# A hybrid decoder step on one core: new orders of the instruction lists of all five engines

## The chip, the cores and the metric

The kernel runs on one core of one Trainium2 chip. The metric is the device time of one execution in microseconds; the time before is the median of three runs.

## What is computed

One inference step of a one-layer decoder trunk. A prompt of 2048 tokens (with 16 learned meta tokens in front) and 8 sample sequences of 4 tokens go through

```python
h = rmsnorm(x, norm_pre);  c = split(h @ w_in)               # 1024 -> 14 groups of 256 columns, and one of 16
A: gated linear attention, 4 heads of 64, decay log_sigmoid(low_rank(c["a_lr"])) / 16
B: y = c["b_b"] * dwconv3(c["b_c"] * c["b_v"])
C: HGRN2, the same recurrence with decay from c["c_f"], key 1 - f, query silu(c["c_q"])
D: trailing means over 2, 4, 8, 16 tokens minus the token, 64 x 64 map per group
mix = concat(A, B, C, D), each times silu of its own z columns
y = x + rmsnorm(mix @ w_out, norm_post)
```

and the recurrent states of both sets are returned.

## The kernel before, in words

The work is cut into tiles: tile 0 holds the 16 meta tokens and the 32 sample tokens, tiles 1 to 8 (NT = 8) hold 256 prompt tokens each, in two halves of 128. For each tile i, fourteen projections (`proj`, line 861, in two halves of 24 products of 256 columns; `values_proj`, line 879, for the values) go through two PSUM banks in turn, in the order of a list (`fill_order`, line 70); before a projection starts, `fill_wait` (line 853) waits until the projection two places ahead was read. Weights and activations are float16 in a high and a low part, so each projection is three products, high by high, high by low, low by high.

The two recurrences (br = 0 for A, br = 1 for C) need scores inside each half. For tiles 2 to 8 they are made in three steps, `scores(i, br, 1)`, `(i, br, 2)` and `(i, br, LAST)` (line 946). For each, GpSimd (POOL) makes differences (`exponents`) and, after ScalarE (ACT) has taken their exp (`level_exp`), products with query and key (`factors`); TensorE (PE) multiplies 64 by 64 blocks; VectorE (DVE) copies the masked result (`copy_scores`, line 2208). Then come `transpose_keys` (1034), `updates` (1047), `attend` (1062), `recall` (1077, which adds the state times the decayed query; it waits for `query_decay`, line 2271) and `head_sums` (1129). These use 64*64 or 128*64 parts of the array, `low_rank` (898) uses 128*32, and the projections, `transpose_keys`, `log_alpha` (917), the first `head_sums` and `out_product` (1148, the product with w_out of the tile before) the whole 128*128.

The gates of a tile go D, A, B, C, each through ACT and DVE by turns: `gate_in`, `gate_abs`, `gate_log`, `gate_min`, `gate_sigmoid`, `gate`, `mix_hi`, `mix_lo`. The output of the tile before is normalised by `y_norm` (ACT, 1769) and `y_out` (DVE, 2479) in two halves and stored.

From tile 3 on, the normed x of the next tile reaches its transposed place by DMA: per half, `x_norm` (1517) and `x_hi` on ACT, `x_lo` (2122) on DVE, then `turn_upper` (513) and `turn_lower` (518), DMAs that transpose the high and the low part. There is one buffer for x, so `load_x(i, 1)` (483), the load of the second half, waits for `x_lo(i, 0)`. `low_rank(i)` waits for all four turns of tile i. SyncE (SP) issues all DMAs in one order; it waits in front of each.

What sets the order is written out by hand: each engine has one list of steps (SP from line 548, POOL 767, PE 1252, ACT 1824, DVE 2517), with one stretch for tiles 0 and 1, one loop `for i in range(2, NT)` (lines 581, 810, 1359, 1980, 2669) and one stretch for tile NT. Semaphores between the lists count steps, so a list can be reordered as long as each step still waits for what it needs. A half of a step stands as a tuple: `proj(i, "c_q", (0,))`.

Of the kernel before, what the change touches and what calls it, by code (L numbers as in the profile page):

```python
# [193 lines left out]
def program(nc, a, outs):  # L194
    ctx = ExitStack()
    with ctx:
# [285 lines left out]
        def _(sp):  # L482
# [285 lines left out]
        def _(_pool):  # L768
# [8 lines left out]
            key_exponents(0, 1)  # L777
            key_product(0, 0)
            exponents(1, 0, 0)
            exponents(0, 1, LAST)  # L780
            factors(0, 1, LAST)
            exponents(1, 0, 1)
            exponents(1, 0, 2)
            key_product(0, 1)
            factors(1, 0, 0)
            factors(1, 0, 1)
            exponents(1, 0, 3)
            key_exponents(1, 0)
# [6 lines left out]
            key_product(1, 0)  # L795
            exponents(1, 1, 0)
            exponents(1, 1, 1)
            exponents(1, 1, 2)
            factors(1, 1, 0)
            exponents(1, 1, 3)  # L800
            factors(1, 1, 1)
            exponents(1, 1, 4)
            factors(1, 1, 2)
# [27 lines left out]
            key_exponents(NT, 0)  # L831
            exponents(NT, 0, 0)
            factors(NT, 0, 0)
            exponents(NT, 0, 1)
            factors(NT, 0, 1)
            exponents(NT, 0, 2)
            factors(NT, 0, 2)
            exponents(NT, 0, LAST)
            factors(NT, 0, LAST)
            exponents(NT, 1, 0)  # L840
            factors(NT, 1, 0)
            key_product(NT, 0)
            exponents(NT, 1, 1)
            factors(NT, 1, 1)
            exponents(NT, 1, 2)
            exponents(NT, 1, LAST)
            factors(NT, 1, 2)
            factors(NT, 1, LAST)
            key_exponents(NT, 1)
# [403 lines left out]
        def _(_pe):  # L1253
            pe.wait_ge(once["cf32"], 16)
            transpose_x(0, 0)
            low_rank(0)
            transpose_x(1, 0)
# [7 lines left out]
            proj(1, "a_q", (1,))  # L1265
            proj(0, "c_f")
            proj(1, "a_k", (0,))
            proj(1, "a_k", (1,))
            proj(0, "c_q")
            scores(0, 0, LAST)  # L1270
# [3 lines left out]
            transpose_keys(0, 0)  # L1274
            values_proj(0, 0)
            proj(1, "c_q", (0,))
            scores(0, 1, LAST)
            proj(1, "c_q", (1,))
            proj(0, "d_v")
            attend(0, 0)  # L1280
            recall(0, 0, (0,))
            sample_updates(0)
            recall(0, 0, (1,))
            values_proj(1, 0, (0,))
            recall(0, 0, (2,))
            updates(0, 0)
            recall(0, 0, (3,))
            proj(0, "d_z")
            head_sums(0, 0)
            values_proj(1, 0, (1,))  # L1290
            scores(1, 0, 0)
            attend(0, 1)
            pool_product(0)
            recall(0, 1, (0,))
            proj(0, "a_z")
            sample_updates(1)
            scores(1, 0, 1)
            transpose_keys(0, 1)
            recall(0, 1, (1,))
            values_proj(1, 1, (0,))  # L1300
            scores(1, 0, 2)
            proj(0, "c_z")
            recall(0, 1, (2,))
            recall(0, 1, (3,))
            updates(0, 1)
            values_proj(1, 1, (1,))
            scores(1, 0, 3)
            head_sums(0, 1)
            sample_updates(2)
            proj(0, "b_c")  # L1310
# [10 lines left out]
            proj(1, "d_z", (0,))  # L1321
            attend(1, 0)
            updates(1, 0)
            scores(1, 1, 0)
            proj(1, "d_z", (1,))
# [10 lines left out]
            out_small(0)  # L1336
# [3 lines left out]
            out_turn(1)  # L1340
            proj(1, "b_v", (0,))
            proj(1, "b_v", (1,))
            transpose_x(2, 0)
            proj(1, "b_b", (0,))
            scores(1, 1, LAST)
            proj(1, "b_b", (1,))
            proj(1, "b_z", (0,))
            transpose_x(2, 1)
            proj(1, "b_z", (1,))
            low_rank(2)  # L1350
            transpose_keys(1, 1)
            log_alpha(2)
            updates(1, 1)
            proj(1, "c_z", (0,))
            attend(1, 1)
            recall(1, 1)
            proj(1, "c_z", (1,))
            head_sums(1, 1)
            for i in range(2, NT):
# [6 lines left out]
                values_proj(i, 0, (0,))  # L1366
                values_proj(i, 0, (1,))
# [457 lines left out]
        def _(_act):  # L1825
# [154 lines left out]
            for i in range(2, NT):  # L1980
# [53 lines left out]
                if i < NT:  # L2034
                    alpha_log(i + 1)
# [836 lines left out]
```

## Time and profile before

| what | value |
|---|---|
| median of 3 runs | 976.23 us (974.3 to 976.72) |
| span of the profiled execution, its first to its last instruction | 971.9 us |
| TensorE busy in it | 941.3 us (97%) |
| VectorE, ScalarE, GpSimd busy | 609.0, 430.6, 366.4 us |
| granted TensorE clock, mean | 0.996 |

The profiled execution has no time of its own beside its span; the three runs were timed without a profile. Busy times are sums of the instructions' own spans, overlaps counted once. "Idle before" is the time for which an engine stood still ahead of an instruction, with what released it behind the arrow.

### The profile page before, as it was taken

Reading aid. Unit: us, or ns where it says so; the run is one execution under the profiler, and the core shown is the slowest. Engines: PE = TensorE matmul, PEld = TensorE weight load, DVE = VectorE, ACT = ScalarE, POOL = GpSimd, SP = SyncE. Lnnn points to the kernel's source line nnn. Section 1 sums busy time; section 2 is a strip of 40 time slices with the busy share of each in tenths; the row PEclk is TensorE's granted clock in tenths of the full one; section 3 lists DMA queues with packets and bytes.
Section 4 is the critical chain, followed back from the end, with each engine's and each line's share of the span. In section 5 each row is a group of like instructions: output and inputs, shape, how many; then the busy total and the mean of one; then the engine's idle time right before and its main releaser. Section 6 shows DMA issues by size and latency. Waiting matters only on the chain.

```text
span 971.9 us, 24291 instructions
## 1 busy us (share of the span) xinstructions
PE 941.3 (97%) x10428; PEld 708.6 (73%) x10428; DVE 609.0 (63%) x1051; ACT 430.6 (44%) x835; POOL 366.4 (38%) x456
## 2 busy tenths in 40 slices
PE   3999999999999999999999999999999999999997
PEld 3866888766886588766886588857886677857783
DVE  6988886358753774448753675537754576447654
ACT  7966465333552354432642343433643334414423
POOL 1464440376006630267005640268004650067200
PEclk9999999999999999999999999999999999999999
DMA  9900531001310113001310104001220104001101
GB/s 336 383 18 5 183 96 65 1 14 54 69 42 2 44 35 99 1 1 45 79 54 2 44 24 109 2 1 46 66 66 2 45 23 88 1 1 46 66 7 44
DMA packets 41548, 56.08 MB, mean 58 GB/s; under 512 B 27808, under 2 KB 28633, under 8 KB 41433
## 3 DMA queue, kind: packets, MB, share of 16 engines
q1 hardware_dynamic: 41441, 54.53, 18.2%
q8 instruction: 82, 1.34, 0.6%
q14 instruction: 25, 0.20, 0.1%
HBM read 38.46 MB, written 9.86 MB: 50 GB/s over the span
## 4 chain that ended last, share of the span: by engine, by line
PE 69%; DVE 13%; ACT 8%; DMA 4%; issue 3%; POOL 2%; SPq 1%; DVEq 0%; ACTq 0%; POOLq 0%
PE pj L874 33%; PE op L1161 15%; PE pj L893 8%; DVE A L2234 3%; PE sc L964 2%; DVE xres L2127 2%; DMA h<-xres 1%; ACT xres L1534 1%; PE sc L1205 1%; PE op L1205 1%; ACT w_hi L1505 1%; DMA wo_hi<-in_w_units 1%; PE m L1073 1%; DVE wo_lo L2111 1%; PE pj L926 1%
## 5 line engine op out<-in xcount | busy, mean ns | idle before, releaser
L874 PE MATMUL pj<-h,w_hi 128*128 128x256 f16 (+1 forms) x3456 | 382.3, 264 | 0.5 <-ACT VI L1627 0.3
L874 PEld LDWEIGHTS pj<-h,w_hi 128*128 128x128 f16 x3456 | 308.2, 98 | 50.1 <-issue 9.2
L874 PE MATMUL pj<-h,w_lo 128*128 128x256 f16 (+1 forms) x1728 | 208.1, 263 | 0.0
L874 PEld LDWEIGHTS pj<-h,w_lo 128*128 128x128 f16 x1728 | 157.3, 98 | 17.4
L2234 DVE COPY_PREDICATED A<-cu8w,sc 64x384 f32<-64x384 uint8 (+1 forms) x168 | 74.0, 441 | 34.6 <-PE sc L964 31.3
L715 POOL TENSOR_TENSOR G<-B 128x256 f32<-128x256 f32 x17 | 12.2, 720 | 169.5 <-DVE B L2160 159.0
L2224 DVE COPY A<-sc 64x256 f32<-64x256 f32 x28 | 11.8, 421 | 86.6 <-PE sc L964 86.4
L893 PE MATMUL pj<-w_hi,h 128*128 128x512 f16 (+1 forms) x272 | 63.3, 379 | 0.0
L731 POOL TENSOR_TENSOR G<-G,Q 128x256 f32<-128x256 f32 x17 | 14.1, 828 | 113.9 <-ACT K L1485 96.6
L1161 PE MATMUL op<-wo_hi,m_hi 128*128 128x512 f16 x224 | 53.0, 379 | 0.0
L2452 DVE SCALAR_TENSOR_TENSOR X<-X 128x512 f32<-128x512 f32 x32 | 22.1, 692 | 49.2 <-ACT X L1485 46.8
L1161 PE MATMUL op<-wo_hi,m_lo 128*128 128x512 f16 x224 | 52.9, 379 | 0.0
L1161 PE MATMUL op<-wo_lo,m_hi 128*128 128x512 f16 x224 | 52.9, 379 | 0.0
L1485 ACT ACTIVATE X<-pj 128x512 f32<-128x512 f32 x40 | 23.6, 589 | 65.9 <-PE pj L874 57.4
L893 PEld LDWEIGHTS pj<-w_hi,h 128*128 128x128 f16 (+1 forms) x272 | 26.5, 98 | 29.8 <-issue 0.2
L2459 DVE SCALAR_TENSOR_TENSOR X<-X 128x512 f32<-128x512 f32 x32 | 22.7, 709 | 33.6 <-ACT X L1742 33.6
L765 POOL TENSOR_TENSOR K<-K,G 128x512 f32<-128x512 f32 x8 | 10.3, 1290 | 86.3 <-ACT G L1667 86.3
L1161 PEld LDWEIGHTS op<-wo_hi,m_lo 128*128 128x128 f16 x224 | 21.9, 98 | 26.4
L1161 PEld LDWEIGHTS op<-wo_lo,m_hi 128*128 128x128 f16 x224 | 21.9, 98 | 26.4
L653 POOL TENSOR_TENSOR G<-G,Q 128x384 f32<-128x384 f32 (+2 forms) x42 | 35.6, 875 | 14.3 <-ACT G L1640 14.3
L1640 ACT ACTIVATE G<-G 128x768 f32<-128x768 f32 (+1 forms) x28 | 18.0, 684 | 51.0 <-POOL G L642 51.0
L1640 ACT ACTIVATE h<-h 128x768 f32<-128x768 f32 (+1 forms) x28 | 18.4, 679 | 46.7 <-POOL h L642 45.5
(358 smaller groups left out, 1656.3 us busy)
## 6 DMA issues: line engine op xcount, KB each, us to landing
xin<-in_x_prompt SPq DMA_DIRECT2D x16, 512.0 KB, 4.4
wo_hi<-in_w_units SPq DMA_DIRECT2D x16, 512.0 KB, 7.4
xres<-in_x_prompt SPq DMA_DIRECT2D x15, 512.0 KB, 3.6
out_y_prompt<-xres SPq DMA_DIRECT2D x14, 512.0 KB, 2.6
wo_lo<-in_w_units SPq DMA_DIRECT2D x12, 512.0 KB, 7.0
xres<-in_w_out SPq DMA_DIRECT2D x8, 256.0 KB, 3.2
gpost<-in_w_out SPq DMA_DIRECT2D x8, 256.0 KB, 3.0
m_hi<-in_x_prompt SPq DMA_DIRECT2D x1, 512.0 KB, 5.4
```

The lines of the kernel that those rows point to most:

```text
L653: pool.tensor_tensor(v, v, blocks(q_of(i, br), w)[:, :, a_ + 1:4], ALU.mult).then_inc(*give(pool, "gm", i, n + a_ + 1))
L874: m = pe.matmul(b[:, j * T:(j + 1) * T], w[:, k, col + 128 * j:col + 128 * j + 128], h[:, k, :], start=(n == 0 and k == 0), stop=(n == 2 a ...
L893: m = pe.matmul(b[0:C, :], h[:, k, c * CH:c * CH + C], w[:, k, col:col + 2 * GW], start=(n == 0), stop=(n == 23))
L964: m = pe.matmul(half(SC[hh], u)[:, col:col + 96], half(keys, hh)[:, j, 64 * n:64 * n + 64], half(queries, hh)[:, j, 96 * n:96 * n + 96], s ...
L1161: m = pe.matmul(op[0:C, 512 * n:512 * n + 512], x[:, k, c * CH:c * CH + C], w[:, k, 512 * n:512 * n + 512], start=(p == 0 and k == 0), sto ...
L1205: m = pe.matmul(last_bank(c, n), x[:, k, c * CH:c * CH + CH], w[:, k, 512 * n:512 * n + 512], start=(sec == 0 and p == 0 and k == k0), sto ...
L1485: act.activation(out[:, :, 0:T], pair(bank(i, name), T), ACT.Copy, scale=scale).then_inc(*give(act, sem, i, k))
L1640: act.activation(v, v, ACT.Exp, scale=SCALE[br]).then_inc(*give(act, "ge", i, exps_done(i, br, lv) - n))
L2127: dve.scalar_tensor_tensor(x_halves[1], XIN[:, :], rms_of(i, c), x_halves[0], ALU.mult, ALU.subtract).then_inc(*give(dve, "xlo", i, c + 1))
L2234: m = dve.copy_predicated(to[:, :, :, (a_ + 1) * w:4 * w], mk[:, :, cols].unsqueeze(1).broadcast_to([64, 8, 16 // w, (3 - a_) * w]), from_ ...
L2452: dve.scalar_tensor_tensor(e_of(i)[:, :, 0:T], z, -1.0, z, ALU.mult, ALU.max).then_inc(*give(dve, "zab", i, n + 1))
L2459: dve.scalar_tensor_tensor(E, X1[:, :, 0:T], 0.0, E, ALU.min, ALU.subtract).then_inc(*give(dve, "zls", i, n + 1))
```

## The change

Only the lists' orders change; no step is added, removed or altered. The loop for tiles 2 to 7 of each engine:

```diff
 # SP
 for i in range(2, NT + 1):
-    load_res(i - 1, 0)
     if i < NT:
         load_x(i + 1, 0)
+    load_res(i - 1, 0)
     store_y(i - 1, 0)
     load_res(i - 1, 1)
     store_y(i - 1, 1)
...
         turn_lower(i + 1, 0)
+        turn_lower(i + 1, 1)
         turn_upper(i + 1, 1)
-        turn_lower(i + 1, 1)
```

```diff
 # POOL
     exponents(i, 0, 0)
+    key_exponents(i, 0)
+    exponents(i, 0, 1)
     factors(i, 0, 0)
-    exponents(i, 0, 1)
     factors(i, 0, 1)
     exponents(i, 0, 2)
+    exponents(i, 0, LAST)
     factors(i, 0, 2)
-    exponents(i, 0, LAST)
     factors(i, 0, LAST)
-    key_exponents(i, 0)
     exponents(i, 1, 0)
+    exponents(i, 1, 1)
     key_product(i, 0)
-    exponents(i, 1, 1)
     factors(i, 1, 0)
     factors(i, 1, 1)
+    key_exponents(i, 1)
     exponents(i, 1, 2)
+    exponents(i, 1, LAST)
     factors(i, 1, 2)
-    exponents(i, 1, LAST)
     factors(i, 1, LAST)
-    key_exponents(i, 1)
     key_product(i, 1)
```

```diff
 # PE, from the values on
     values_proj(i, 0, (0,))
+    values_proj(i, 1, (0,))
     values_proj(i, 0, (1,))
-    values_proj(i, 1, (0,))
+    scores(i, 0, 1)
     values_proj(i, 1, (1,))
-    scores(i, 0, 1)
     proj(i, "c_q", (0,))
     proj(i, "c_q", (1,))
-    out_product(i - 1, 0, 0)
-    scores(i, 0, 2)
-    out_product(i - 1, 0, 1)
-    scores(i, 0, LAST)
     proj(i, "d_v", (0,))
     proj(i, "d_v", (1,))
+    scores(i, 0, 2)
+    out_product(i - 1, 0, 0)
+    scores(i, 0, LAST)
+    out_product(i - 1, 0, 1)
     transpose_keys(i, 0)
-    out_product(i - 1, 1, 0)
-    out_product(i - 1, 1, 1)
+    proj(i, "d_z", (0,))
     attend(i, 0)
     updates(i, 0)
+    out_product(i - 1, 1, 0)
     scores(i, 1, 1)
+    pool_product(i)
     recall(i, 0)
-    pool_product(i)
-    proj(i, "d_z", (0,))
+    out_product(i - 1, 1, 1)
     proj(i, "d_z", (1,))
+    proj(i, "a_z", (0,))
     scores(i, 1, 2)
     head_sums(i, 0)
-    proj(i, "a_z", (0,))
+    proj(i, "a_z", (1,))
     scores(i, 1, LAST)
     proj(i, "b_c", (0,))
-    proj(i, "a_z", (1,))
+    proj(i, "b_v", (0,))
     proj(i, "b_c", (1,))
     transpose_keys(i, 1)
-    proj(i, "b_v", (0,))
     proj(i, "b_v", (1,))
     updates(i, 1)
     attend(i, 1)
     proj(i, "b_b", (0,))
     proj(i, "b_b", (1,))
     recall(i, 1)
-    low_rank(i + 1)
     proj(i, "b_z", (0,))
-    head_sums(i, 1)
+    low_rank(i + 1)
     proj(i, "b_z", (1,))
+    head_sums(i, 1)
     log_alpha(i + 1)
     proj(i, "c_z", (0,))
     proj(i, "c_z", (1,))
```

```diff
 # ACT, from the first half of the output norm on
     y_norm(i - 1, 0)
     keys_out(i, 0)
-    pooling_values(i)
-    level_exp(i, 1, 1)
     level_exp(i, 1, 2)
+    level_exp(i, 1, LAST)
+    square(i, 0)
     y_norm(i - 1, 1)
-    square(i, 0)
-    level_exp(i, 1, LAST)
     gate_in(i, "D")
+    gate_log(i, "D")
+    key_decays(i, 1)
     inv_rms(i, 0)
-    gate_log(i, "D")
     gate_sigmoid(i, "D")
-    x_norm(i + 1, 0)
-    x_hi(i + 1, 0)
-    key_decays(i, 1)
+    gate_in(i, "A")
     decays(i, 1)
     mix_hi(i, "D")
-    gate_in(i, "A")
     gate_log(i, "A")
+    x_norm(i + 1, 0)
+    x_hi(i + 1, 0)
     gate_sigmoid(i, "A")
+    conv_gate(i)
     keys_out(i, 1)
+    x_norm(i + 1, 1)
     mix_hi(i, "A")
-    conv_gate(i)
-    x_norm(i + 1, 1)
     x_hi(i + 1, 1)
     square(i, 1)
```

```diff
 # DVE, from the last score copy of branch 0 on
     copy_scores(i, 0, LAST)
     query_decay(i, 0)
+    y_out(i - 1, 0)
+    states(i, 0, 0)
     pooling(i)
-    states(i, 0, 0)
+    pool_out(i)
     copy_scores(i, 1, 1)
-    pool_out(i)
-    states(i, 0, 1)
     y_out(i - 1, 1)
+    gate_abs(i, "D")
+    states(i, 0, 1)
     copy_scores(i, 1, 2)
-    gate_abs(i, "D")
     gate_min(i, "D")
+    gate(i, "D")
+    gate_abs(i, "A")
+    mix_lo(i, "D")
+    copy_scores(i, 1, LAST)
     normalise(i, 0)
-    gate(i, "D")
-    copy_scores(i, 1, LAST)
-    gate_abs(i, "A")
     x_lo(i + 1, 0)
-    query_decay(i, 1)
     gate_min(i, "A")
     gate(i, "A")
-    mix_lo(i, "D")
+    convolution(i)
     states(i, 1, 0)
     x_lo(i + 1, 1)
-    convolution(i)
+    query_decay(i, 1)
     conv_out(i)
     states(i, 1, 1)
     mix_lo(i, "A")
```

The stretches for tiles 0 and 1 and for tile NT are reordered in the same manner. Of these, the first steps of ACT and DVE, head_sums(1, 0) on PE, and the last steps of PE:

```diff
 # ACT, tiles 0 and 1
     x_hi(0, 0)
     upper(0)
-    low_rank_out(0)
     upper(1)
     x_hi(1, 0)
+    x_norm(1, 1)
+    low_rank_out(0)
     upper(2)
     upper(3)
-    x_norm(1, 1)
     alpha_log(0)
 # DVE, tiles 0 and 1
     lower(1)
     x_lo(1, 0)
+    x_scale(1, 1)
     lower(2)
     lower(3)
-    x_scale(1, 1)
     alpha_sum(0)
 # PE, tile 1
+    proj(1, "a_z", (0,))
+    proj(1, "a_z", (1,))
     recall(1, 0)
-    proj(1, "a_z", (0,))
     scores(1, 1, 1)
-    proj(1, "a_z", (1,))
     proj(1, "b_c", (0,))
+    proj(1, "b_c", (1,))
     scores(1, 1, 2)
     head_sums(1, 0)
-    proj(1, "b_c", (1,))
 # PE, end of tile NT
-    out_section(1, 0)
-    out_section(0, 1)
     out_section(1, 1)
+    out_section(1, 0)
     out_section(2, 0)
+    out_section(2, 1)
     out_section(3, 0)
-    out_section(2, 1)
     out_section(3, 1)
```

## Rows read from the trace of the kernel before

**Rows 1.** The page, busy time of each engine

```profile
PE 941.3 (97%) x10428; PEld 708.6 (73%) x10428; DVE 609.0 (63%) x1051; ACT 430.6 (44%) x835; POOL 366.4 (38%) x456
```

**Rows 2.** Table by stage: length, busy of each engine, granted clock, DMA share, GB/s

```profile
93.90:100.30 6.40, 6.40 (x120) 4.33 (x120) 4.27 (x14) 1.80 (x8) 0.00 (x0) 0.52 0.43 113
500.80:611.40 110.60, 110.38 (x1154) 82.61 (x1153) 65.89 (x113) 45.58 (x85) 42.96 (x54) 1.00 0.14 39
834.20:966.40 132.20, 130.88 (x1226) 92.20 (x1223) 75.26 (x123) 44.98 (x87) 44.60 (x54) 1.00 0.08 26
```

**Rows 3.** TensorE's groups by form: busy us, mean ns, idle before and its releaser

```profile
L1138 PE MATMUL m<-X,cf 128*128 128x256 f32 x40 | 11.0, 399 | 0.9 <-DVE S L2292 0.9
L913 PE MATMUL pj<-h,w_lr 128*32 128x256 f16 x128 | 6.6, 274 | 3.3 <-DMA h<-xres 3.1 <-ACT gpost L1485 0.2
```

**Rows 4.** TensorE's timeline in tile 4: start us, length us, instructions

```profile
412.36 1.89 PE L893 MATMUL pj<-w_lo,h 128*128 128x512 f16 x8
414.08 1.89 PE L893 MATMUL pj<-w_hi,h 128*128 128x512 f16 x8
415.90 0.46 PE L1001 MATMUL sc<-G 64*64 64x64 f32 x16
...
416.96 1.92 PE L874 MATMUL pj<-h,w_hi 128*128 128x256 f16 x16
...
419.59 1.91 PE L874 MATMUL pj<-h,w_hi 128*128 128x256 f16 x16
...
454.65 1.92 PE L874 MATMUL pj<-h,w_hi 128*128 128x256 f16 x16
...
486.12 1.09 PE L1100 MATMUL m<-Q,S 64*64 64x128 f32 x16
487.78 0.82 PE L913 MATMUL pj<-h,w_lr 128*32 128x256 f16 x16 [0.56 <-DMA h<-xres]
```

**Rows 5.** ACT's timeline: x_norm in tile 5, y_norm in tile 8

```profile
590.90 1.06 ACT L1534 ACTIVATE xres<-xin 128x1024 bf16<-128x1024 f32 x1
...
905.83 1.02 ACT L1779 ACTIVATE X<-op 128x1024 bf16<-128x1024 f32 x1 [5.81 <-PE op L1161]
```

**Rows 6.** DVE's timeline: y_out and x_lo in tile 5, y_out in tile 8

```profile
570.37 1.28 DVE L2484 SCALAR_TENSOR_TENSOR op<-op,sy,gpost 128x1024 f32<-128x1024 f32 x1
...
584.96 1.28 DVE L2127 SCALAR_TENSOR_TENSOR xres<-xin,sx,xres 128x1024 f16<-128x1024 f32 x1
...
593.82 1.28 DVE L2127 SCALAR_TENSOR_TENSOR xres<-xin,sx,xres 128x1024 f16<-128x1024 f32 x1 [2.23 <-ACT xres L1545]
...
907.54 1.29 DVE L2484 SCALAR_TENSOR_TENSOR op<-op,sy,gpost 128x1024 f32<-128x1024 f32 x1 [4.01 <-ACT sy L1785]
```

**Rows 7.** SyncE's timeline in tile 5: the load, two turns, the next load

```profile
586.26 0.33 SPq L497 DMA_DIRECT2D xin<-in_x_prompt  x1
...
593.86 1.23 SPq L516 DMA_TRANSPOSE h<-xres  x1
595.14 1.32 SPq L520 DMA_TRANSPOSE h<-xres  x1
598.41 0.33 SPq L510 DMA_DIRECT2D xres<-in_x_prompt  x1
```

**Rows 8.** DMA issues: KB each, median us to landing

```profile
xin<-in_x_prompt SPq DMA_DIRECT2D x16, 512.0 KB, 4.4
```

**Rows 9.** TensorE's timeline in tiles 0 and 1

```profile
18.95 1.97 PE L942 MATMUL op<-cf,m_hi 128*128 128x128 f32 x8 [5.94 <-DVE m_hi L2120]
...
93.90 0.75 PE L1234 MATMUL pj<-cf,xres 128*16 128x128 f32 x4 [1.79 <-DVE xres L2411]
```

**Rows 10.** TensorE's timeline in tile 8

```profile
870.35 0.89 PE L964 MATMUL sc<-G 64*64 64x96 f32 x32 [0.94 <-POOL G L657]
...
892.73 0.46 PE L1001 MATMUL sc<-h 64*64 64x64 f32 x16 [0.35 <-POOL G L657]
```

More of the change, by code:

```diff
@@ L1321, in _ @@
             proj(1, "d_z", (0,))
+            proj(1, "d_z", (1,))
             attend(1, 0)
@@ L1340, in _ @@
             out_turn(1)
+            proj(1, "b_v", (1,))
             proj(1, "b_v", (0,))
-            proj(1, "b_v", (1,))
+            scores(1, 1, LAST)
             transpose_x(2, 0)
             proj(1, "b_b", (0,))
-            scores(1, 1, LAST)
+            attend(1, 1)
+            transpose_keys(1, 1)
             proj(1, "b_b", (1,))
             proj(1, "b_z", (0,))
+            updates(1, 1)
             transpose_x(2, 1)
+            recall(1, 1)
             proj(1, "b_z", (1,))
             low_rank(2)
-            transpose_keys(1, 1)
+            head_sums(1, 1)
             log_alpha(2)
-            updates(1, 1)
             proj(1, "c_z", (0,))
-            attend(1, 1)
-            recall(1, 1)
             proj(1, "c_z", (1,))
-            head_sums(1, 1)
             for i in range(2, NT):
@@ L1402, in _ @@
                 attend(i, 1)
-                if i < NT:
-                    transpose_x(i + 1, 1)
                 proj(i, "b_b", (0,))
+                transpose_x(i + 1, 0)
+                transpose_x(i + 1, 1)
                 proj(i, "b_b", (1,))
                 recall(i, 1)
-                if i < NT:
-                    low_rank(i + 1)
-                else:
-                    tails_out(i)
                 proj(i, "b_z", (0,))
+                low_rank(i + 1)
+                proj(i, "b_z", (1,))
                 head_sums(i, 1)
-                proj(i, "b_z", (1,))
-                if i < NT:
-                    log_alpha(i + 1)
-                else:
-                    out_section(0, 0)
-                    out_section(0, 1)
+                log_alpha(i + 1)
                 proj(i, "c_z", (0,))
@@ L1884, in _ @@
             sample_values(0)
-            upper(26)
+            keys_out(0, 0)
             pooling_values(0)
+            sample_values(1)
+            level_exp(1, 0, 1)
+            square(0, 0)
             decays(0, 1)
-            sample_values(1)
-            square(0, 0)
-            forget_key(1)
             gate_in(0, "D")
-            level_exp(1, 0, 1)
+            level_exp(1, 0, 2)
             inv_rms(0, 0)
             gate_log(0, "D")
-            query_log(1)
+            upper(25)
@@ L1909, in _ @@
+            mix_hi(0, "A")
+            gate_in(0, "C")
+            upper(27)
+            gate_log(0, "C")
+            level_exp(1, 0, 4)
             square(0, 1)
-            level_exp(1, 0, 4)
-            gate_in(0, "C")
             inv_rms(0, 1)
-            gate_log(0, "C")
+            values_out(1, 1)
+            gate_sigmoid(0, "C")
+            conv_gate(0)
+            forget_key(1)
             query_sigmoid(1)
-            mix_hi(0, "A")
-            gate_sigmoid(0, "C")
-            values_out(1, 1)
@@ L1921, in _ @@
             gate_in(0, "B")
+            mix_hi(0, "C")
             tails_store(0)
             gate_log(0, "B")
-            mix_hi(0, "C")
             gate_sigmoid(0, "B")
             mix_hi(0, "B")
+            decays(1, 0)
+            key_decays(1, 0)
+            level_exp(1, 1, 0)
             w_out_upper(0)
@@ L1929, in _ @@
             pooling_values(1)
-            level_exp(1, 1, 0)
-            keys_out(1, 0)
             w_out_upper(2)
@@ L2562, in _ @@
             lower(20)
+            lower(21)
+            forget_sum(1)
             query_silu(0)
-            forget_in(1)
-            copy_scores(0, 0, LAST)
-            lower(21)
             lower(22)
-            query_decay(0, 0)
             lower(23)
-            forget_sum(1)
             query_in(1)
+            states(0, 0, 0)
             pooling(0)
+            lower(24)
             copy_scores(0, 1, LAST)
+            gate_abs(0, "D")
+            normalise(0, 0)
+            sample_decay(0)
@@ L2587, in _ @@
+            lower(25)
             gate_abs(0, "A")
             copy_scores(1, 0, 1)
+            gate_min(0, "A")
             sample_add(1)
-            gate_min(0, "A")
+            gate(0, "A")
+            lower(26)
+            mix_lo(0, "D")
+            gate_abs(0, "C")
+            states(0, 1, 0)
+            lower(27)
             query_min(1)
-            gate(0, "A")
             copy_scores(1, 0, 2)
+            gate_min(0, "C")
             sample_decay(1)
-            states(0, 1, 0)
@@ L2728, in _ @@
             copy_scores(NT, 0, LAST)
+            query_decay(NT, 0)
             y_out(NT - 1, 0)
-            query_decay(NT, 0)
-            pooling(NT)
             states(NT, 0, 0)
             copy_scores(NT, 1, 1)
+            pooling(NT)
+            pool_out(NT)
             y_out(NT - 1, 1)
+            states(NT, 0, 1)
             gate_abs(NT, "D")
-            pool_out(NT)
-            states(NT, 0, 1)
             copy_scores(NT, 1, 2)
@@ L2749, in _ @@
             conv_out(NT)
+            query_decay(NT, 1)
             states(NT, 1, 0)
-            states(NT, 1, 1)
             mix_lo(NT, "A")
             gate_abs(NT, "B")
+            states(NT, 1, 1)
             gate_min(NT, "B")
```

375 lines of the change are left out of this document (180 added, 195 removed).

## The prediction

> **What bounds the kernel now.** I read the page first: TensorE is busy for 941.3 of the 971.9 us span [rows 1], so the question is only what it does in that time and where it stands still. The table by stage then gives one steady tile (110.6 us, of which 110.38 busy) and the last tile (132.2 us, 130.88 busy) [rows 2]: six steady tiles are two thirds of the span, and in them the kernel is bound by the order of TensorE's own instructions. The view of TensorE's groups shows what it still waits for: the low-rank product, 3.1 us in all six tiles, always for the DMA that turns the next tile's h; and in the first tiles 0.9 us at a whole head_sums [rows 3]. Last, the timeline of one steady tile shows what a step costs: eight 512-wide products take 1.72 us (412.36 to 414.08), but 1.82 when a 64*64 step follows (414.08 to 415.90), so the way into small products costs 0.10 us; half a projection takes 2.63 us (416.96 to 419.59) [rows 4]. A profiled span of 971.9 stands beside a median of 976.23 over three runs; I make the sum on the span's rows and put the difference on the median. About 0.3% (2.9 us) is what a measurement can tell from no change.
>
> **The change, part by part. Changes of tiling.** The steady loop's PE list has nine stretches of split products before (the three scores of branch 0; attend, updates, score, recall and pooling in one; two more scores; updates with attend; recall with low_rank; the last head_sums). After it has eleven: out_product(i-1,1,0) now stands between updates(i,0) and scores(i,1,1), and half a b_z between recall(i,1) and low_rank. Each cut adds one way in, 0.10 us [rows 4]. Its way out was there already where the two neighbours have different tilings (128*64 and 64*64, 64*64 and 128*32), so I take 0.10 and keep 0 and 0.20 as ends. Two per tile: +0.2, six tiles: **+1.2 us** (0 to 2.4). The last tile gains one stretch and the first two lose one: nothing. No product is added or removed anywhere. The Trainium skill, TensorEngine Tiling (Array Packing), Key Properties, says that changing the tiling mode drains TensorE. By that rule every cut pays at both ends, which with the row's price is the upper end, 2.4 us, and no run here separates the two.
>
> **The wait that goes.** low_rank(i+1) waits for the turned h: 0.56 us at 487.78 [rows 4], 3.1 us over six tiles [rows 3]. In the new list half a b_z (2.63 us) comes before it, which is more than the mean wait of 0.51. Had nothing else moved, **-3.1 us**.
>
> **The wait that comes.** The DVE list now runs convolution, states, x_lo(i+1,1), and only then query_decay(i,1); before, query_decay stood ahead of all these. recall(i,1) on TensorE waits for query_decay(i,1) (semaphore qt), so TensorE now stands behind x_lo(i+1,1), which stands behind a DMA load. The chain starts at the end of out_product(i-1,1,1), which the change moves behind recall(i,0), and each link has a row:
> y_norm to y_out is 1.71 us on ACT (905.83 [rows 5] to 907.54 [rows 6]), and the ACT step square before it delays it by some 0.25. From the start of y_out to the end of x_lo(i+1,0) DVE took 570.37 to 586.24, 15.9 us [rows 6]; the new order puts mix_lo D and one states step in between (0.7 and 0.5) and makes gate_abs A wait for ACT ahead of the score copy instead of behind it (0.7), so 17.8. The load of the second half of x is issued by SyncE as x_lo(i+1,0) ends (586.26 [rows 7]); ACT starts on it 4.64 later (590.90 [rows 5]; the median landing is 4.4 [rows 8]); x_lo(i+1,1) starts 2.92 after that (593.82 [rows 6]). mix_hi A now stands between, 0.55, x_lo itself takes 1.28, query_decay 0.69. Sum: 0.25 + 1.71 + 17.8 + 4.64 + 2.92 + 0.55 + 1.28 + 0.69 = 29.8 us.
> TensorE on its side: from the end of out_product to recall(i,1) it has the same steps as before between 454.65 and 486.12 [rows 4], 31.47 us, less one half projection that now stands elsewhere (2.63): 28.8. So recall waits 1.0 us, less the 0.25 by which TensorE itself is late on the same links (head_sums(i,0) behind states(i,0,1), updates(i,1) behind keys_out(i,1), both of which come out within 0.2 us of their turn): 0.75. Landings of 4.0 and 5.1 would make it 0.25 or 1.4.
> low_rank then waits too: SyncE now issues turn_lower(i+1,1) ahead of turn_upper(i+1,1), so the second turn starts 1.28 later (593.86 to 595.14), and h is ready 3.27 after that (598.41, where the next load in the queue was released) [rows 7]: 4.55 us after x_lo, against 0.7 + 1.0 (recall) + 2.7 (half b_z) = 4.4 for TensorE. That leaves 0.15. New waits in a tile: 0.25 + 0.75 + 0.15 = 1.15 us, six times **+6.9 us** (0.5 to 1.8 a tile: +3 to +11). out_product(i-1,1,0) waits for y_out(i-1,0), and half a d_z with attend and updates is what covers it; I make it even and cost it at nothing; without that cover it is a few tenths a tile. load_res now goes behind load_x(i+1,0), whose condition was met a tile earlier: nothing. The POOL list moves key_exponents(i,1) behind scores(i,1,1), with some 3 us left before scores(i,1,2): nothing.
>
> **Start and last tile.** transpose_x(1,1) waited 5.94 us (18.95 [rows 9]); x_norm(1,1) and x_scale(1,1) move ahead of two weight conversions, so it comes some 2.5 us sooner, but the first projection still needs the fourth lower(3) on DVE, and log_alpha(1) still needs low_rank_out(1), behind the same nine conversions on ACT plus one level_exp: 0 (-1 to +1). Between 26 and 130 us TensorE waits some 4 us, the largest 1.79 at tails_out(0) [rows 9], and head_sums(1,0) 0.9 [rows 3]. The latter now has two half projections more ahead of it and goes; tails_out(0) still follows b_v(0) at the same distance and waits for the same convolution, so it stays. I take **-1.3** (-5 to +3). In the last tile scores(8,0,2) waited 0.94 and scores(8,1,1) 0.35 [rows 10]; four-block exponents now run ahead of the copies, and both have several us in hand: -1.3. Against it, out_section(3,0) is followed at once by out_section(3,1), so the first half's norm ends closer to the second half's: +0.5 (0 to 1). Sum of the last tile **-0.8**.
>
> **Sum:** +1.2 - 3.1 + 6.9 - 1.3 - 0.8 = +2.9, taken as +3: 976.23 + 3 = 979.2 us.
>
> **The rivals.** (A) The forecast: recall(i,1) waits instead of low_rank. For it speaks that each link has a duration that hardly varies; against it, that a chain of a dozen links is summed and only its last microsecond counts. Own range 977 to 985. Chance 0.44.
> (B) No measurable change: the loads land as early as the shortest and the new waits come to about 0.5 a tile, what they replace. Then 1.2 - 3.1 + 3 - 1.3 - 0.8 = -1: 975. Chance 0.28.
> (C) Faster: query_decay is in time, since the gates' steps overlap more than I let them, so low_rank's wait goes and nothing comes: 1.2 - 3.1 - 1.3 - 0.8 = -4: 972; with tails_out(0) in time as well, another 1.8 and the slow clock behind it: 968. For it: TensorE's cover misses by 1 us of 29. Chance 0.20.
> (D) Much slower: after the 1.79 us wait at 93.90 the granted clock stood at 0.52 for 6.4 us (the lower of its two levels, 1.2 instead of 2.4 GHz) [rows 2, 9], so a wait there cost its length and about 3 us more. If the new wait at recall falls long enough to do the same in two or three tiles, 6 to 10 us come on top of (A): 986 to 990. It decides at a landing well over 5 us. Chance 0.08.
> That the change does not do what its few words say is part of (A): counted from the list, the changes of tiling grow by twelve.
>
> **How the numbers follow.** 979.2 is (A). The range 971 to 986 takes in (B), most of (C) and the edge of (D). Slower by over 0.3%: about three fifths of (A), all of (D), and a little for unknown waits in the first tiles: 0.42. Faster by over 0.3%: (C) and a part of (B): 0.26. Within: 0.32.
>
> **What would show it.** Right: in TensorE's groups, idle time before recall(i,1) (line 1100) put down to DVE's query_decay, 0.3 to 1.4 us in each steady tile; low_rank's wait for the DMA nearly gone; a steady tile of about 111.3 us instead of 110.6; no waits at scores in the last tile. Wrong: recall without idle time, or a steady tile at or under 110.6.

## The result, and the profile after

The changed kernel takes 979.65 us (median of 4 runs) against 975.26 us for the kernel before on the same chip: 1.006 times, 95% interval 1.0048 to 1.0073. The profiled execution of the kernel after has a time of its own of 979.52 us and a span of 977.7, against 971.9 before. By the starts of log_alpha(3), log_alpha(8) and the last product on TensorE, the two spans, and those of two experiments told below (f1: the changed kernel's order with instruction loads moved; g3: the order of before with the last tile of after, and instruction loads moved), divide so (us):

| stretch | before | after | f1 | g3 |
|---|---|---|---|---|
| start to log_alpha(3) | 272.89 | 275.62 | 275.26 | 272.67 |
| five steady tiles, to log_alpha(8) | 555.10 | 559.43 | 554.33 | 553.25 |
| to the last product | 138.00 | 136.57 | 136.58 | 136.55 |
| behind it | 5.93 | 6.09 | 6.10 | 6.09 |
| span | 971.9 | 977.7 | 972.3 | 968.5 |

After minus before: +2.7, +4.3, -1.4, +0.2. The table by stage of the kernel after, against [rows 2] (same columns): the stretch behind tails_out(0), one steady tile and the last tile.

```profile
98.20:104.60 6.40, 6.40 (x123) 4.65 (x124) 5.32 (x15) 2.30 (x9) 2.53 (x4) 0.58 0.43 147
505.22:617.63 112.41, 110.65 (x1155) 82.79 (x1153) 67.89 (x113) 45.45 (x85) 45.19 (x54) 1.00 0.15 39
841.26:972.03 130.77, 130.74 (x1226) 92.11 (x1223) 69.16 (x120) 43.97 (x86) 43.57 (x54) 1.00 0.07 23
```

A steady tile is 112.41 us instead of 110.60, and 1.5 of the 1.8 us more is standstill (1.76 against 0.22). The last tile stands still for 0.03 us instead of 1.3: the waits at scores [rows 10] are gone, and that part of the change works. TensorE's groups of the kernel after, against [rows 3], say who waits:

```profile
L1100 PE MATMUL m<-Q,S 64*64 64x128 f32 x256 | 17.2, 273 | 0.7 <-DVE Q L2270 0.7
...
L1138 PE MATMUL m<-X,cf 128*128 128x256 f32 x40 | 10.9, 396 | 1.8 <-issue 1.8
L913 PE MATMUL pj<-h,w_lr 128*32 128x256 f16 x128 | 6.6, 274 | 4.6 <-DMA h<-xres 3.9 <-issue 0.7
```

recall (L1100) waits for query_decay as forecast, but only 0.7 us in all, in two tiles. low_rank (L913) waits 4.6 us, more than the 3.3 of before, although half a projection now stands in front of it. Tile 5 of the kernel after on TensorE, against [rows 4]:

```profile
602.40 1.09 PE L1100 MATMUL m<-Q,S 64*64 64x128 f32 x16 [0.26 <-DVE Q L2270]
603.43 1.92 PE L874 MATMUL pj<-h,w_hi 128*128 128x256 f16 x16
605.18 1.04 PE L874 MATMUL pj<-h,w_lo 128*128 128x256 f16 x8
607.41 0.81 PE L913 MATMUL pj<-h,w_lr 128*32 128x256 f16 x16 [1.19 <-DMA h<-xres]
```

And SyncE's queue in the same tile, against [rows 7]: the second turn_lower ends the first row (the row holds both), then come turn_upper, the next load and load_res, which waits for the turns' landing.

```profile
593.32 9.68 SPq L520 DMA_TRANSPOSE h<-xres  x2
603.10 1.27 SPq L516 DMA_TRANSPOSE h<-xres  x1
604.42 1.49 SPq L497 DMA_DIRECT2D xin<-in_x_prompt  x1
607.37 0.33 SPq L510 DMA_DIRECT2D xres<-in_x_prompt  x1
```

From the last turn's issue to the release it is 4.27 us (603.10 to 607.37), where [rows 7] have 3.27 (595.14 to 598.41). That one microsecond, which three of the six steady tiles show (those whose low_rank waits 1.2 to 1.5 us, at 495, 607 and 720 us), is what the experiments had to explain.

### The profile page after: what moved, and what is told of

Read it like the earlier page. It is cut to its first block, busy times and chain, and to the rows that moved or that the text cites. A ratio compares the mean times of both kernels' runs of the same rounds, so it can differ in the third digit from the quotient of the medians.

```text
span 977.7 us, 24291 instructions
## 1 busy us (share of the span) xinstructions
PE 945.5 (97%) x10428; PEld 710.7 (73%) x10428; DVE 612.8 (63%) x1051; ACT 429.1 (44%) x835; POOL 371.7 (38%) x456
## 4 chain that ended last, share of the span: by engine, by line
PE 78%; DVE 8%; ACT 5%; DMA 4%; POOL 2%; issue 1%; SPq 1%; DVEq 0%; ACTq 0%; POOLq 0%
PE pj L874 42%; PE op L1161 13%; PE pj L893 9%; PE sc L964 2%; DMA xin<-in_x_prompt 1%; DMA h<-xres 1%; PE m L1073 1%; PE op L1205 1%; PE m L1100 1%; PE pj L926 1%; PE sc L1024 1%; DMA xres<-in_w_out 1%; DMA wo_hi<-in_w_units 1%; PE sc L1205 1%; DVE A L2227 1%
## 5 line engine op out<-in xcount | busy, mean ns | idle before, releaser
L874 PEld LDWEIGHTS pj<-h,w_hi 128*128 128x128 f16 x3456 | 311.6, 99 | 49.8 <-issue 6.9
L893 PE MATMUL pj<-w_hi,h 128*128 128x512 f16 (+1 forms) x272 | 65.5, 385 | 0.0
L2445 DVE SCALAR_TENSOR_TENSOR X<-X 128x512 f32<-128x512 f32 x32 | 26.0, 811 | 57.4 <-ACT X L1482 55.4
L2477 DVE SCALAR_TENSOR_TENSOR op<-op,sy,gpost 128x1024 f32<-128x1024 f32 (+1 forms) x15 | 19.4, 1291 | 35.1 <-ACT sy L1782 35.1
L653 POOL TENSOR_TENSOR G<-G,Q 128x384 f32<-128x384 f32 (+2 forms) x42 | 39.8, 975 | 0.0
L1776 ACT ACTIVATE X<-op 128x1024 bf16<-128x1024 f32 (+1 forms) x15 | 15.3, 1023 | 48.5 <-PE op L1161 46.6
L1161 PEld LDWEIGHTS op<-wo_hi,m_hi 128*128 128x128 f16 x224 | 19.9, 97 | 22.8 <-issue 1.2
```

The costliest lines, as they stand in the source:

```text
L653: pool.tensor_tensor(v, v, blocks(q_of(i, br), w)[:, :, a_ + 1:4], ALU.mult).then_inc(*give(pool, "gm", i, n + a_ + 1))
L874: m = pe.matmul(b[:, j * T:(j + 1) * T], w[:, k, col + 128 * j:col + 128 * j + 128], h[:, k, :], start=(n == 0 and k == 0), stop=(n == 2 a ...
L893: m = pe.matmul(b[0:C, :], h[:, k, c * CH:c * CH + C], w[:, k, col:col + 2 * GW], start=(n == 0), stop=(n == 23))
L1161: m = pe.matmul(op[0:C, 512 * n:512 * n + 512], x[:, k, c * CH:c * CH + C], w[:, k, 512 * n:512 * n + 512], start=(p == 0 and k == 0), sto ...
L1776: act.activation(junk[0:C, :], op[0:C, :], ACT.Square, scale=OS, accum_out=sy[0:C, c:c + 1]).then_inc(*give(act, "ss", i, c + 1))
L2445: dve.scalar_tensor_tensor(e_of(i)[:, :, 0:T], z, -1.0, z, ALU.mult, ALU.max).then_inc(*give(dve, "zab", i, n + 1))
```

## The experiments

**First group: which edit of the loop makes h late, and a doubt about the first tile.** Theory L blamed the load that now starts beside the last turn; theory T the order of the two turns.

e1, the load back behind load_res:

```diff
-                if i < NT:
-                    load_x(i + 1, 0)
                 load_res(i - 1, 0)
+                if i < NT:
+                    load_x(i + 1, 0)
```

> The changed kernel with one edit on SyncE: the reload of the residual, load_res(i-1,0), is issued ahead of load_x(i+1,0) again, so that the next 512 KB load stands behind the landing of the turns and not beside it. Theory L (the load that the change lets go 1.3 us behind the last turn slows that turn): the last turn lands about 3.3 us after its issue instead of 4.25, h is ready about 1 us sooner, low_rank's wait in the tiles with i+1 from 5 to 7 falls from 1.2 to 1.5 us to 0.2 to 0.5, and the run is 3 to 4 us below the changed kernel, about 976 us, 1.002 of the kernel before. Theory T (the order of the two turns alone makes h late, the load lies beside them at no cost): no wait changes, 979.5 us, 1.006.

Measured: 978.41 us, 1.0042 (1.0026 to 1.0058) of the kernel before. low_rank's wait did not shrink:

```profile
L913 PE MATMUL pj<-h,w_lr 128*32 128x256 f16 x128 | 6.6, 274 | 5.0 <-DMA h<-xres 4.2 <-issue 0.8
```

L falls. The last turn takes 4.66 us here (603.06 to 607.72) with no load beside it.

e2, the turns' order back:

```diff
-                    turn_lower(i + 1, 1)
                     turn_upper(i + 1, 1)
+                    turn_lower(i + 1, 1)
```

> The changed kernel with one edit on SyncE: turn_upper(i+1,1) is issued ahead of turn_lower(i+1,1) again. Theory T: h is ready about 1.2 us sooner, so low_rank's wait falls from 1.2 to 1.5 us to 0 to 0.3 in each of the late tiles, 4 us below the changed kernel, 975.5 us, 1.002 of the kernel before or less. Theory L: the same 1.2 us as long as the load stays beside the last turn, as the turn then starts sooner; L and T differ in the time from the last turn's issue to the release of load_res, 4.2 us by L (as in the changed kernel), 3.3 by T. By either, the waits at recall (0.3 to 0.5 us in two tiles) and at head_sums (0.3) stay.

Measured: 974.21 us, 1.0003 (0.9991 to 1.0015), as T had it. low_rank's wait is nearly gone:

```profile
L913 PE MATMUL pj<-h,w_lr 128*32 128x256 f16 x128 | 6.6, 274 | 0.3 <-DMA h<-xres 0.3
```

But T explains 1.28 us of issue, which the forecast had already counted, and not why the last turn itself took 3.4 us here, in the tile at 602 us, and 4.3 to 4.7 in the same tile of the other two. In two later tiles of e2 it took 4.9 and 4.2 us as well (708.55 to 713.42 and 819.52 to 823.71), and low_rank waited 0.33 us in the first and not at all in the second: with the turns in the order of before and half a b_z ahead of low_rank there is room for a slow turn.

e3, both of these and `query_decay(i, 1)` back to its place behind `x_lo(i + 1, 0)`:

> The changed kernel with three edits in the steady loop: both pairs on SyncE as before (load_res ahead of load_x, turn_upper ahead of turn_lower), and query_decay(i,1) on VectorE back to its place right behind x_lo(i+1,0). If the whole chain x_lo, query_decay, turns is what the steady tiles lost, low_rank and recall wait for nothing, a steady tile is 110.6 busy plus 0.3 at head_sums, 110.9 us, against 112.4, and the run is 5 to 6 us below the changed kernel: 974 us, 0.999 of the kernel before. If VectorE is full in that stretch, query_decay ahead of x_lo(i+1,1) makes h 0.7 us later, and of the 1.2 us at low_rank only a part goes: 976 to 977, 1.002.

Measured: 974.45 us, 1.0003 (0.9989 to 1.0017). recall and low_rank wait for nothing, and every steady tile is 111.1 to 111.2 us, but not 110.9: updates (L1058) now waits 0.26 us per tile for keys_out on ScalarE.

```profile
L913 PE MATMUL pj<-h,w_lr 128*32 128x256 f16 x128 | 7.3, 292 | 0.0
L1058 PE MATMUL m<-VI,G 128*64 128x64 f32 x128 | 5.5, 228 | 1.6 <-ACT G L1672 1.6
```

e4, one edit in TensorE's list of the first tiles, where the change had put the small products of four steps in a row:

```diff
             updates(0, 0)
+            values_proj(1, 0, (0,))
             recall(0, 0, (2,))
             recall(0, 0, (1,))
-            values_proj(1, 0, (0,))
```

> The changed kernel with one edit in the first tile: half of the values' projection of tile 1, values_proj(1,0,(0,)), stands ahead of two of the four recall steps of tile 0 again, instead of behind all of them, so that small products no longer stand in one row of 2.8 us on TensorE. In the changed kernel the granted clock fell to the lower level right behind that row (0.50 to 0.54 from 65 to 68 us) though TensorE had not waited, and 12 products of 512 columns took 4.66 us there against 2.93 in the kernel before. Theory R (the row of small products is what lets the clock fall): the clock stays at 1.00 there, 1.6 us gained, 978 us, 1.0045 of the kernel before. Theory W (the clock falls there for the waits of the first 27 us, or by chance): it stays low in the same stretch, 979.5 us, 1.006.

e4 measured: 976.94 us, 1.0030 (1.0019 to 1.0041), below both cases; in the place that theory R named, the clock no longer falls. The table by stage of the kernel after, TensorE alone, shows the two falls of the clock that the kernel before did not have:

```profile
26.72:33.00 6.28, 6.28 (x38) 0.73 0.90 317
65.00:69.00 4.00, 4.00 (x13) 0.57 0.00 0
```

and of e4 around the second place:

```profile
60.00:70.00 10.00, 10.00 (x164) 1.00 0.01 3
```

**What the DMA rows show.** The view of DMA traffic cuts a stretch into 40 slices; each digit is the busy share of the 16 DMA engines in tenths. Here are 4.2 us of the kernel before around the two last turns of the tile at 598 us (low_rank's wait: 0.15 us):

```profile
DMA  0399999999999649999999999951000000000000
```

And 4.4 us of the kernel before at the one tile in which low_rank waited 1.68 us (821 us):

```profile
DMA  3999999999989699999990000000000000699980
GB/s 65 212 228 214 221 209 205 219 195 184 203 173 224 135 216 202 214 198 135 42 9 0 0 0 0 0 0 5 9 7 12 9 9 9 128 277 298 286 164 0
...
q8 instruction: 1, 0.02, 2.3%
```

And 4.2 us of the kernel after, at 603 us:

```profile
DMA  2999999999999389999997000000000049999914
...
q8 instruction: 1, 0.02, 1.9%
```

The same two turns run in one piece in the first stretch, and in the other two with a hole of well over a microsecond, in which only 5 to 12 GB/s move, before the last quarter of them lands. In both stretches with a hole, and not in the first, one packet of the instruction queue (q8, 16 KB) passed: 1.9% of 16 engines over 4.2 us is 1.3 us of one engine. The page of the kernel after counts 82 such packets:

```profile
q8 instruction: 82, 1.34, 0.6%
```

Over TensorE's 20856 instructions (10428 products, as many weight loads) that is one per 254. The Trainium skill, Runtime: NRT & Kernel Launch, Instruction fetch mechanics, says that an engine's instructions are fetched in blocks of 16 KiB, 256 instructions, on a DMA queue of its own, and that crossing a block is mostly hidden; size and spacing agree with the trace, but for a turn that shares the DMA engines with such a block the stretches above show no hiding. In the kernel after, such a packet lies in or just ahead of the last turns of four of the six steady tiles (and one of another queue in a fifth); in the kernel before in one; in e2 the turns start 1.2 us earlier against TensorE's own steps, and in two tiles the packet comes just as they end, while in the two with the slow turn above it falls into them. A steady tile holds 1152 products and as many weight loads, 2304 instructions, so at one packet per 254 that is an estimated 9.07 packets a tile: a packet stands at nearly the same place in each of several neighbouring tiles, and the hits come in rows. So theory I: when an instruction block is fetched against a turn is what moved.

**Second group: the packets moved, the order kept.** A row of tiny products in a wait at the start shifts TensorE's instruction count and leaves every engine's order as it is. f1, in the changed kernel (f2 has the same with 56, behind log_alpha(0), in the kernel before):

```diff
+        def filler(n, name):
+            b = bank(0, name)
+            for _ in range(n):
+                pe.matmul(b[0:2 * RANK, 0:4], w_lr[:, 0, :], w_lr[:, 0, 0:4], start=True, stop=True)
...
             low_rank(0)
+            filler(80, "la")
             log_alpha(0)
```

> The changed kernel, every engine's order as it is, with 80 tiny products (32 columns of weights, 4 of data, written to a bank that log_alpha(0) overwrites) put on TensorE in its wait ahead of log_alpha(0). They add some 160 instructions with their weight loads, 2.4 us or less, in a wait of 2.96 us, and so move the moments at which the trace shows a 16 KB packet of the instruction queue (one per some 256 instructions of TensorE) against everything behind. Theory I (a turn that such a packet falls into takes 1.0 to 1.3 us more, and this is what made low_rank wait): the packets now fall 6 us ahead of the second pair of turns in the tiles of 490, 603 and 715 us, the 2048 packets of a pair take 2.8 us there instead of 3.8 to 4.1, low_rank's waits of 1.20, 1.19, 1.47 become 0 to 0.4, one such wait may come in the tile of 380 us; 3 us below the changed kernel, 1.003 of the kernel before. Theory T (the order of the two turns makes the second one slow): all waits as they are, 1.006.

Measured: 972.64 us, 0.9990 (0.9981 to 1.0000), better than the 1.003 expected by theory I. The rows of f1: a steady tile, TensorE's groups (by form) of low_rank, the DMA slices of 4.2 us around the last turns at 602 us, with their median time to landing.

```profile
498.21:609.04 110.83, 110.52 (x1154) 82.70 (x1153) 67.83 (x112) 45.47 (x85) 45.17 (x54) 1.00 0.14 39
```

```profile
L913 PE MATMUL pj<-h,w_lr 128*32 128x256 f16 x128 | 6.6, 274 | 0.7 <-issue 0.7
```

```profile
DMA  2999999999996589999999999692939498987987
...
h<-xres SPq DMA_TRANSPOSE x2, 3.2
```

No hole (the traffic behind slice 26 is the next loads), no wait at low_rank but one of 0.66 us in the first steady tile, where a packet of another instruction queue passed, and none at recall. The tile shown falls from 112.4 to 110.83, and the five steady tiles from 559.43 to 554.33, with the change's order of turns, loads and query_decay untouched. Against T this decides: the order did not make the turn slow. By e2 and f1 together the wait of low_rank in the changed list needs both, a turn that is issued 1.28 us late and a packet that falls into it.

> The kernel before, every engine's order as it is, with 56 such products (112 instructions with their weight loads) behind log_alpha(0), in a wait of 5.9 us. Theory I: the 16 KB instruction packets now fall into the second pair of turns in four or five of the six steady tiles instead of in one (817.7), so a pair takes 3.6 to 4.2 us there instead of 2.8, low_rank waits 1.2 to 1.6 us in each of these instead of 0.2 to 0.56, and not 1.68 at 821: 4 us slower, 978 us, 1.004 of the kernel before, with nothing moved. Theory T, or that these packets do no harm: same time, 1.000, and the waits as they were.

f2 measured: 974.35 us, 1.0008 (0.9996 to 1.0020); the expectation was wrong in number. The packet fell into the turns of two tiles, not of four or five, low_rank waited 1.08 and 1.30 us there and 0.17 to 0.18 in the other four (821 us among them, 1.68 before): where it fell it cost what theory I says, but where it would fall was badly foreseen.

**Two repairs that failed.** f3 took the last tile's lists into the kernel before and moved low_rank alone:

```diff
                 recall(i, 1)
+                proj(i, "b_z", (0,))
                 if i < NT:
                     low_rank(i + 1)
                 else:
                     tails_out(i)
-                proj(i, "b_z", (0,))
                 head_sums(i, 1)
```

> The kernel before with two parts of the change alone: in the steady loop low_rank(i+1) behind the first half of b_z instead of ahead of it (head_sums(i,1) then follows it, so no stretch of split products is cut), and the last tile's lists on all engines as in the changed kernel. By the traces of both kernels: low_rank's six waits (3.0 us in all, 1.68 of them where an instruction packet fell into the turn) go, the last tile is 1.3 us shorter, no new wait: 4 us faster, 970 us, 0.996. If the wait moves to the next one in line instead (head_sums(i,1) or log_alpha(i+1) behind low_rank_out on ScalarE), only the last tile's part is left: 972.6, 0.9987.

Measured: 975.72 us, 1.0022 (1.0011 to 1.0033). low_rank waits for nothing and the last tile is 1.3 us shorter, as expected; but b_z itself now waits 1.04 to 1.24 us in each tile for its PSUM bank, which the convolution's last step on VectorE has to free:

```profile
601.27 0.94 PE L874 MATMUL pj<-h,w_hi 128*128 128x256 f16 x7 [1.04 <-DVE X L2430]
```

Both cases expected were wrong: the next wait was one in front of low_rank, not behind it.

f4 is the changed kernel with the edits of e2 and e4 and, on VectorE:

```diff
+                states(i, 0, 1)
                 y_out(i - 1, 1)
                 gate_abs(i, "D")
-                states(i, 0, 1)
```

> The changed kernel with three repairs: turn_upper(i+1,1) ahead of turn_lower(i+1,1); states(i,0,1) on VectorE ahead of y_out(i-1,1) and gate_abs(i,D), so that head_sums(i,0) does not wait 0.31 us in each tile; in the first tile values_proj(1,0,(0,)) between the recall steps. If the three add up: 4.1 (turns, as the run with that edit alone showed in the loop) + 1.9 + 1 to 2 us below the changed kernel, 971.5 us, 0.9975 of the kernel before. If states ahead delays y_out and with it x_lo and the turns, low_rank or recall waits 0.3 to 0.5 more in each tile and the 1.9 are not seen: 973.5, 0.9995.

f4 measured: 978.39 us, 1.0043 (1.0027 to 1.0060; its profiled execution was its shortest, 974.9 span). head_sums no longer waits, but updates does, 0.92 us in each tile, for keys_out on ScalarE, the same wait as in e3 and longer. keys_out stands in ScalarE's list behind a step of gate A that waits for VectorE; that states, put ahead of the gates there, is what makes it late is argued, and no run separates it.

```profile
593.56 0.69 PE L1058 MATMUL m<-VI,G 128*64 128x64 f32 x16 [0.92 <-ACT G L1672]
```

**Third group: a control, the mirror, and two versions to keep.** g4 is f1 with 128 fillers instead of 80; g2 the kernel before with 36; g1 is f1 with the edit of e4; g3 the kernel before with the last tile of after and 84 fillers.

> Control of f1: the changed kernel with 128 tiny products in the same place instead of 80, some 256 instructions with their weight loads, which is about one whole distance between two 16 KB instruction packets. They take 3.7 us, some 0.7 more than the wait they stand in. Theory I: the packets fall where they fell in the changed kernel, so low_rank waits 1.2 to 1.5 us again in three or four steady tiles and the run stands at 1.006 to 1.007 of the kernel before. If it was the tiny products themselves that helped f1 (TensorE kept busy in a wait, the first tiles' timing), this kernel is as fast as f1, 0.999.

g4 measured: 978.91 us, 1.0043 (1.0027 to 1.0059). It lies below the 1.006 to 1.007 expected, but with the count shifted by about a whole block the waits are back, and the five steady tiles take 559.15 us (559.43 in the kernel after, 554.33 in f1), so the fillers as such did not help f1. The waits are not at their old places: low_rank waits for the turns in two tiles, not in three, and part of the wait moved to recall (L1105 here), where packets fell beside the tile's first two turns and the load of x between them.

```profile
L1105 PE MATMUL m<-Q,S 64*64 64x128 f32 x256 | 17.2, 273 | 2.4 <-DVE Q L2276 2.4
...
L913 PE MATMUL pj<-h,w_lr 128*32 128x256 f16 x128 | 6.8, 281 | 2.4 <-DMA h<-xres 2.0 <-issue 0.2
```

> The kernel before, every order as it is, with 36 tiny products (72 instructions) behind log_alpha(0). Read between the kernel before (packet 4.5 to 7.6 us behind the start of the pair of turns in five tiles, 1.4 in the last) and f2 (1.3 behind it to 3.5 ahead of it), the packets should fall into the pair in about four tiles, those of 376 to 709 us. Theory I: low_rank waits 1.0 to 1.5 us in these and 0.2 in the others: 2 to 4 us slower, 1.002 to 1.004, with nothing moved. Rival: 1.000.

g2 measured: 975.28 us, 1.0012 (1.0004 to 1.0021), below the range expected. The packet fell into the turns of three tiles (380, 491 and 603 us), and low_rank waited 1.67, 1.16 and 1.35 us there, 4.7 in all, with nothing moved; the DMA slices of the first show the hole again. The wait at 821 us was gone.

```profile
L913 PE MATMUL pj<-h,w_lr 128*32 128x256 f16 x128 | 6.7, 278 | 4.7 <-DMA h<-xres 4.7
```

```profile
DMA  0699999999996399999999999800000000000450
...
q8 instruction: 1, 0.02, 1.4%
```

> f1 (the changed kernel with 80 tiny products, no packet in a pair of turns) and, in the first tile, values_proj(1,0,(0,)) between the recall steps, so that small products stand in no row of 2.8 us. Theory R: no fall of the granted clock between 60 and 70 us; it cost 1.6 us there in the changed kernel: 971 us, 0.9975 of the kernel before. If the falls of the clock only move to another place of the first 130 us: 972.6, 0.999, as f1.

g1 measured: 971.17 us, 0.9966 (0.9953 to 0.9979), clock 1.00 from 60 to 70 us. One packet still fell beside a tile's first two turns and the load between them (813.87), and recall waited 1.31 us there.

> The kernel before with the last tile's lists of the changed kernel alone, and 84 tiny products behind log_alpha(0), to move the instruction packets ahead of every pair of turns. Last tile 1.3 us shorter (as in f3), low_rank waits 0.2 us in all six steady tiles, without the 1.68 at 821: 2.8 us less than the kernel before, 970.7 us, 0.997. If a packet falls into the pairs all the same, 1 us back for each.

g3 measured: 972.46 us, 0.9978 (0.9967 to 0.9990), close to the 0.997 expected. All six steady tiles wait alike (low_rank 0.15 to 0.23 us, the group's 1.0 us by the DMA):

```profile
L913 PE MATMUL pj<-h,w_lr 128*32 128x256 f16 x128 | 6.5, 274 | 1.2 <-DMA h<-xres 1.0 <-ACT gpost L1491 0.2
```

```profile
492.00:602.66 110.66, 110.43 (x1155) 82.63 (x1153) 65.92 (x112) 45.62 (x84) 42.96 (x54) 1.00 0.14 39
```

g1 and g3 both beat the kernel before, by 0.3% and 0.2%, and the kernel after.

## Why the prediction was right in its number and wrong in its steps

The forecast was 979.2 us, the median 979.65. The spans differ by 5.8 us against a sum of +2.9, and the terms came out otherwise than forecast. Of the signs that it named one came, the waits at scores that go; recall stood idle in two of the six steady tiles and not in each, low_rank's wait grew, and the steady tile shown took 112.4 us and not 111.3 (the forecast's own terms add up to 111.4).

- **Changes of tiling, +1.2 forecast.** Without a packet in the turns TensorE is busy 110.52 us in a steady tile of the changed order (f1) and 110.43 in the old one (g3): 0.09 us for the two cuts together, +0.5 over six tiles. The 0.10 per cut was twice too much, and the upper end of 2.4 is further off. In the kernel after, with its waits, the tile shown is busy 110.65 us against 110.38; what of those 0.27 the cuts cost no row separates. The Trainium skill, TensorEngine Tiling (Array Packing), Key Properties, says that a change of the tiling mode drains TensorE; f1 and g3 show 0.09 us for two such cuts, and no run shows whether that is a drain.
- **low_rank's wait, -3.1 forecast, and 0.15 per tile back.** This step failed. In the six steady tiles the wait grew from 3.1 to 4.6 us. The forecast took 3.27 us for the last turn from one tile [rows 7]; the row with 3.1 us for all tiles [rows 3] hid that 1.68 of them belonged to one tile, in which an instruction block had been fetched against the turn. The other five waited 0.15 to 0.56 us, 0.27 in the mean and not 0.51, and the landing of a turn was not a constant. The same kind of fetch made the wait of the kernel after.
- **recall behind query_decay, 0.75 per tile forecast (rival A).** This step failed too. The wait came in two tiles, 0.48 and 0.26 us, and is zero in f1, where the chain, without a packet in it, is in time, as rival C had said. It takes 28.5 to 28.9 us there and not 29.8, and query_decay ends 0.1 to 0.5 us ahead of recall. Two links were mis-sized: VectorE's stretch from y_out to the end of x_lo(i+1,0) is 17.15 us and not 17.8, and from there to ScalarE's start on the second half of x it is 3.8 to 4.2 us and not 4.64. The 4.64 was ScalarE's own list and not the load: in the kernel before ScalarE starts 4.66 or 4.67 us behind x_lo in five of six tiles, whether the load lands after 3.8 or after 4.5 us, and [rows 5] show no wait for the DMA. In the new order ScalarE does wait for the load, in f1 and in the kernel after (tile at 602 us) so:

```profile
594.11 1.06 ACT L1537 ACTIVATE xres<-xin 128x1024 bf16<-128x1024 f32 x1 [1.32 <-DMA xin<-in_x_prompt]
597.01 1.06 ACT L1531 ACTIVATE xres<-xin 128x1024 bf16<-128x1024 f32 x1 [2.09 <-DMA xin<-in_x_prompt]
```

  In the second a packet passed beside the first turns and the load, ScalarE started 4.53 us behind x_lo, and the chain took 29.2 us. A's total was met by another mechanism.
- **head_sums and updates behind VectorE and ScalarE, 0.25 per tile.** head_sums(i,0) waits 0.31 us in each tile, which goes when states stands ahead (f4): right in place and about in size. updates does not wait in the kernel after.
- **load_res behind load_x: nothing.** Right, e1 shows it.
- **Start and tiles 0 and 1, -1.3 forecast, within -5 to +3.** It was +2.7. head_sums(1,0) waits no more, as forecast; but tails_out(0) waits longer, 2.69 instead of 1.79 [rows 9]:

```profile
98.19 0.60 PE L1234 MATMUL pj<-cf,xres 128*16 128x128 f32 x4 [2.69 <-DVE xres L2404]
```

  That wait does not make the +2.7: in e1 and f1, with the same lists for the first tiles, it is 0.70 and 0.71 us, and log_alpha(3) starts at 275.10 and 275.26 us all the same. And the granted clock stood at its lower level (1.2 instead of 2.4 GHz) in two more places, at 28 and 65 us. At 65 us TensorE had not waited; it had run 2.8 us of small products in a row (61.75 to 64.58), and the 12 products of 512 columns behind them took 4.4 us (64.58 to 68.96), where the same 12 took 2.7 in the kernel before (61.89 to 64.58). Five of the six profiled executions with that row showed a fall between 61 and 66 us (not e2), none of the three without (e4, f4, g1). One of the five with the start of before showed one too (g2), so the row makes the fall likely, and it is not the only way to it. These 1.7 us were no part of the forecast.
- **Last tile, -0.8 forecast.** -1.3: the waits at scores went (-1.3 forecast), the tail grew by 0.2 instead of 0.5. f3 and g3 show it alone.

Without packets, and with the start set aside, the change is worth +0.2 us per steady tile (554.33 against 553.25 in five, f1 and g3) and -1.3 in the last tile, close to nothing. Its measured 0.6% is for the most part where instruction blocks and the clock happened to fall; that the forecast of +3 was met is in good part luck: the waits are about as long as forecast, but stand elsewhere and have another cause.

Open: why a packet that keeps one DMA engine busy for about 1.3 us holds up the last quarter of both turns (the 5 to 12 GB/s in the hole look like one of 16 engines still working), why f4's other executions were longer than its profiled one, and what sets the clock's falls at the start apart from one execution to the next.

## What to carry to other kernels

A sum over tiles hides which tiles make it: when one of six equal tiles waits three times as long as the rest, ask what passed through the DMA engines in that tile before calling the sum a cost per tile. In a long unrolled kernel a reorder of a fraction of a per cent should be measured twice, once with TensorE's instruction count shifted by half a block, since the fetch of the blocks against a late DMA transpose can be worth more than the reorder. A step moved ahead of a wait brings its own wait along (the bank of b_z), so look up what it waits for first.

## What the runs showed of the hardware

A DMA transpose pair that takes 2.8 us on the DMA engines takes 3.5 to 4.4 us when a 16 KB block of TensorE's instructions is fetched in the middle of it; with the packets beside a tile's first two turns this came to 5.1 us in five tiles of the changed kernel (559.43 against 554.33). The granted clock of TensorE fell at different places of the first 132 us in executions with the same lists for the first tiles: at 28, 65 and 99 us in the kernel after, at 26, 63, 77 and 132 in e1, at 96 and 130 in e2, at 63 and 97 in e3. The start up to log_alpha(2), which the edits of e1 to e3 reach with no more than one load at 148 us, took 162.25 to 164.46 us in these four.
